# Two single-pass products for the bias tables, and another order of copies, sums and low parts in the first pair of seven products

## What was changed

The biases' matrix is 128 wide instead of 96, and the buckets' table has 128 partitions instead of 96, so that its load grows from 384 to 512 KB. ScalarE copies the biases to a high part (fp32r), VectorE subtracts it for the low part, and VectorE copies the buckets' half of the loaded table into an fp32r tile; these two VectorE operations stand between the output projection's last sum of the first half and its first sum of the second half. The single fp32 product is replaced by two fp32r products. In the first pair of seven products (q = 0) the copies of p1 and p5 come earlier on ScalarE, p5 goes to a place in SBUF, the high and low part of A22 come before those of S3, and VectorE scales the last plain tile before the low part of S2 and adds c_00 before the sums of the next pair.

```diff
+        def p5_home(q):
+            return up_bank(N_PLAIN + q, 1)[:, HS:S] if q else factor_parts[0][:, 5 * HS:6 * HS]
-        bucket = flat_bias[0:96, 2 * S:3 * S]
+        bucket = v_split[:, 0, 1].rearrange('p t f -> p (t f)')
+        rel_hi, rel_lo = v_split[:, 0, 0, 0], v_split[:, 0, 0, 1]
...
-            sp.dma_start(flat_bias[0:96, 2 * S:4 * S], buckets).then_inc(buckets_in, 16)
+            sp.dma_start(flat_bias[:, 2 * S:4 * S], buckets).then_inc(buckets_in, 16)
...   (GpSimd, q == 0: up_low(HI_A22, 0) now ahead of up_low(HI_S3, 0))
...   (TensorE)
-            pe.wait_ge(buckets_in, 16)
-            pe.matmul(TR[0][0:96], pcol("rel_bias")[0:96], bucket, start=True, stop=True).then_inc(tab_mm, 1)
+            pe.wait_ge(const_ready, 4)
+            pe.matmul(TR[0][:], rel_hi, bucket, start=True, stop=False)
+            pe.matmul(TR[0][:], rel_lo, bucket, start=False, stop=True).then_inc(tab_mm, 1)
...   (ScalarE, before the output projection's second half)
+            act.wait_ge(par_in, 16)
+            act.activation(rel_hi, pcol("rel_bias"), ACT.Copy).then_inc(const_ready, 1)
...   (ScalarE, p5_copied)
-                act.wait_ge(conv_2, 2 * (N_PLAIN + q))
+                if q:
+                    act.wait_ge(conv_2, 2 * (N_PLAIN + q))
-                act.activation(up_bank(N_PLAIN + q, 1)[:, HS:S], R5, ACT.Copy).then_inc(up_moved, 1)
+                act.activation(p5_home(q), R5, ACT.Copy).then_inc(up_moved, 1)
...   (ScalarE, loop over q)
                 if q == 0:
+                    p1_copied(0)
                     conv_0_of(i - 1, 1)
+                    p5_copied(0)
                     up_copy(1)
-                    p1_copied(0)
+                    up_high(HI_A22, 0)
                     up_high(HI_S3, 0)
                     silu(i - 1)
-                    up_high(HI_A22, 0)
...
-                p5_copied(q)
+                if q:
+                    p5_copied(q)
...   (VectorE)
             add_half(T_OUT, 6, 0)
             add_half(T_OUT, 7, 0)
+            dve.wait_ge(const_ready, 2)
+            dve.tensor_tensor(rel_lo, pcol("rel_bias"), rel_hi.bitcast(F32), ALU.subtract).then_inc(const_ready, 1)
+            dve.wait_ge(buckets_in, 16)
+            dve.tensor_copy(bucket, flat_bias[:, 2 * S:3 * S]).then_inc(const_ready, 1)
             add_second(T_OUT, 1, "ffn_norm")
...
+            scaled(N_PLAIN - 1, 1)
             up_sum_low(0, HI_S2)
-            scaled(N_PLAIN - 1, 1)
             for q in range(Q_UP):
...
                     conv(i - 1, 1)
+                    c_00(0)
                 if more:
                     up_sum(q + 1, HI_S1)
                     up_sum(q + 1, HI_S3)
                     up_sum(q + 1, HI_S2)
                 if q:
                     conv(i - 1, 1)
-                c_00(q)
+                    c_00(q)
```

More of the change, by code:

```diff
@@ L103 @@
     (k, q + d) for q in range(Q_UP)
-    for k, d in [(COPY, 1)] * (q == 0) + [(HI_S3, 0)] + [(HI_A22, 0)] * (q == 0) +
+    for k, d in [(COPY, 1), (HI_A22, 0)] * (q == 0) + [(HI_S3, 0)] +
     [(k, 1) for k in (HI_A11, HI_S1, HI_A12, HI_S2, HI_S4, HI_A22)] + [(COPY, 2)]
@@ L109 @@
     (k, q + d) for q in range(Q_UP)
-    for k, d in [(HI_S3, 0)] + [(HI_A22, 0)] * (q == 0) + [(k, 1) for k in (HI_A11, HI_A12, HI_S4, HI_A22)] if q + d < Q_UP]
+    for k, d in [(HI_A22, 0)] * (q == 0) + [(HI_S3, 0)] + [(k, 1) for k in (HI_A11, HI_A12, HI_S4, HI_A22)] if q + d < Q_UP]
 UP_LOW_AT = {kq: i + 1 for i, kq in enumerate(UP_LOW)}
@@ L161 @@
                   ("q_norm", 1), ("k_norm", 1), ("subln", 1), ("sinks", 8), ("lam", 256), ("w_glr", 8 * 16),
-                  ("w_alpha", 256), ("rel_bias", 96)]:
+                  ("w_alpha", 256), ("rel_bias", P)]:
     _cols[_name] = (_n, _n + _w)
@@ L790, in _ @@
             for q in range(Q_UP):
-                up_low(HI_S3, q)
                 if q == 0:
                     up_low(HI_A22, 0)
+                up_low(HI_S3, q)
                 if q + 1 < Q_UP:
@@ L2995, in c_1 @@
                 dve.tensor_tensor(u[:, 0:HS], u3_copy, R2, ALU.add).then_inc(product_added, 1)
-                dve.tensor_tensor(u[:, HS:S], u3_copy, u[:, HS:S], ALU.add).then_inc(product_added, 1)
+                dve.tensor_tensor(u[:, HS:S], u3_copy, p5_home(q), ALU.add).then_inc(product_added, 1)
             def f_low(f):
@@ L3638, in _buckets @@
     own = DIL * (np.arange(256) - (P - 1))
-    a = np.zeros((96, 2 * S), np.float32)
+    a = np.zeros((P, 2 * S), np.float32)
     hot, m = one_hot(every), masks(every)
@@ L3748, in _params @@
     put("w_alpha", np.tile(i["w_alpha2"][0], (8, 1)))
-    rel = np.zeros((96, 96), np.float32)
+    rel = np.zeros((P, P), np.float32)
     for b in range(3):
```

## The program it belongs to

```python
x = x + concat([o_gla, o_swa]) @ w_out
h2 = rms_norm(x, ffn_norm)
u = causal_dwconv(h2 @ w_up, conv_w, conv_b)     # D_FF = 2816, twice
a, bval = split(u, 2)
x = x + (silu(a) * bval) @ w_down
...
bias = rel_bias[t5_bucket(rel)]                   # 32 buckets, 16 heads
logits = q @ k + bias
```

## Where the time went without the edit

| | |
|---|---|
| median of 3 runs | 1697.9 us |
| the profiled execution, its own time | 1697.69 us |
| its span | 1695.7 us |
| TensorE busy | 1686.2 us, 99% of the span |
| VectorE, ScalarE, GpSimd busy | 67%, 54%, 60% |
| granted clock, mean | 0.999 of full speed |
| DMA | 99 GB/s, 30.1% of 16 engines |

### One profiled run, no edit

The page is one execution under the profiler, slowest core; times in us unless marked ns, Lnnn a source line. Parts: engine busy times, 40 slices in busy tenths (PEclk is TensorE's granted clock), DMA queues, the critical chain, the costliest instruction groups (busy, mean ns, idle before and its releaser), DMA issues.

```text
span 1695.7 us, 28394 instructions
## 1 busy us (share of the span) xinstructions
PE 1686.2 (99%) x10031; PEld 1460.5 (86%) x10031; DVE 1131.9 (67%) x2242; ACT 908.9 (54%) x1664; POOL 1021.2 (60%) x1071
## 2 busy tenths in 40 slices
PE   9999999999999999999999999999999999999998
PEld 7778889999888888888989898977777889898988
DVE  6875788887411455667767666777777675757576
ACT  5665658777423444335444444656565454535355
POOL 6543688877554443357575756755554666656666
PEclk9999999999999999999999999999999999999999
DMA  5221333332234322223323233232331243333332
GB/s 196 74 69 63 101 111 115 111 100 88 88 99 143 97 69 84 75 87 112 113 88 112 88 112 91 99 125 85 119 106 50 89 136 100 99 94 106 100 100 75
DMA packets 48523, 168.22 MB, mean 99 GB/s; under 512 B 5216, under 2 KB 6512, under 8 KB 48400
## 3 DMA queue, kind: packets, MB, share of 16 engines
q1 hardware_dynamic: 48112, 166.08, 30.1%
q10 hardware_dynamic: 288, 0.53, 0.1%
HBM read 164.35 MB, written 2.24 MB: 98 GB/s over the span
## 4 chain that ended last, share of the span: by engine, by line
PE 97%; DVE 1%; DMA 1%; ACT 0%; POOL 0%; issue 0%; DVEq 0%; ACTq 0%
PE bank L964 19%; PE bank L883 7%; PE bank L882 7%; PE bank L888 7%; PE bank L1733 6%; PE bank L1742 6%; PE bank L1734 6%; PE bank L1307 3%; PE bank L1315 3%; PE bank L1308 3%; PE bank L982 3%; PE bank L988 3%; PE bank L983 3%; PE bank L1366 2%; PE bank L1357 2%; PE bank L1359 2%
## 5 line engine op out<-in xcount | busy, mean ns | idle before, releaser
L642 POOL TENSOR_TENSOR w_lo<-stage,w_hi 128x256 fp32r<-128x256 f32 x648 | 513.4, 825 | 413.9 <-ACT w_hi L1795 214.4
L1795 ACT ACTIVATE w_hi<-stage 128x1024 fp32r<-128x1024 f32 x162 | 170.5, 1053 | 164.9 <-PE bank L964 50.9
L883 PE MATMUL bank<-xn_lo,w_hi 128*128 128x512 f32 x544 | 211.7, 389 | 0.0
L882 PE MATMUL bank<-xn_hi,w_hi 128*128 128x512 f32 x544 | 211.7, 389 | 0.0
L964 PE MATMUL bank<-xn_hi,w_hi 128*128 128x512 f32 x464 | 188.9, 407 | 0.0
L964 PE MATMUL bank<-xn_lo,w_hi 128*128 128x512 f32 x464 | 181.8, 392 | 0.0
L3487 DVE TENSOR_TENSOR x_space<-x_space,bank 128x256 f32<-128x256 f32 (+1 forms) x217 | 96.9, 455 | 86.5 <-PE bank L1742 84.4
L1742 PE MATMUL bank<-arena 128*128 128x256 f32 x896 | 146.6, 283 | 0.0
L888 PE MATMUL bank<-xn_hi,w_lo 128*128 128x512 f32 x544 | 135.0, 389 | 0.0
L1733 PE MATMUL bank<-arena 128*128 128x256 f32 x512 | 128.8, 283 | 0.0
L1734 PE MATMUL bank<-arena 128*128 128x256 f32 x512 | 128.7, 283 | 0.0
(11 more groups left out here) (512 smaller groups left out, 4355.4 us busy)
## 6 DMA issues: line engine op xcount, KB each, us to landing
stage<-weights SPq DMA_DIRECT2D x185, 512.0 KB, 3.5
stage<-pairs SPq DMA_DIRECT2D x48, 512.0 KB, 3.6
prob<-pairs SPq DMA_DIRECT2D x32, 512.0 KB, 3.5
bias<-table SPq DMA_DIRECT2D x11, 896.0 KB, 6.1
xn_raw<-pairs SPq DMA_DIRECT2D x16, 512.0 KB, 4.2
out<-y SPq DMA_DIRECT2D x8, 256.0 KB, 2.3
x_space<-x_in SPq DMA_DIRECT2D x3, 512.0 KB, 7.3
bias<-swa_table SPq DMA_DIRECT2D x4, 256.0 KB, 3.9
```

The costliest lines, as they stand in the source:

```text
L642: ins = nc.gpsimd.tensor_tensor(w_lo[:, p_, ks], stage[:, p_, ks], w_hi[:, p_, ks].bitcast(F32), ALU.subtract)
L882: pe.matmul(G[p_][:], w_hi[:, p_, k], hi[:, k], start=(first and k == ks[0]), stop=False)
L883: mm = pe.matmul(G[p_][:], w_hi[:, p_, k], lo[:, k], start=False, stop=False)
L1795: act.activation(w_hi[:, p_], stage[:, p_], ACT.Copy).then_inc(hi_ready, 1)
```

## On the chip

Change in run time: +0.43%.

The changed kernel takes 1705.09 us (median; 1704.61 to 1705.84), against 1697.9 us before: ratio 1.0043, 95% interval 1.0032 to 1.0054. It is slower by 7.2 us, in the direction forecast but by more than the range allowed. The profiled execution took 1704.61 us with a span of 1702.6 us, 6.9 us more than before.

A forecast was written before the change was run, and what follows sets the result against it. The prediction took TensorE, busy for 99% of the span, to bound the kernel. Its terms, +5.6 +0.4 -1.0 -0.5 = +4.5 us, gave 1702.4 us against 1697.9 us before, range 1700.4 to 1704.8 us.

The forecast's parts named there:

- the direction forecast: Whole kernel: slower by over 0.2%, given a chance of 0.78; within 0.2% had 0.20, faster by over 0.2% had 0.02.
- Main cause: Before the output projection's second half: VectorE waits for the load of the buckets' table and delays TensorE's tile, +5.6 us.
- The length of the stall: Output projection's second half: TensorE's tile can begin only at about 184.0 to 184.7 us, 5.2 to 5.9 us later.
- The clock: TensorE after the wait for the load: no row shows what its clock does; full before, no time put on it.
- The first pair: First seven-product pair: TensorE's stalls before S2 and S4 (0.34 and 0.68 us) shrink to little, about 1.0 us back.
- Two single-pass products in place of the fp32 bias product: Bias product on TensorE: two fp32 passes take 1.02 us, two single-pass products about 0.5 us less.
- VectorE handing on its low parts late: After the delayed output tile: VectorE starts behind TensorE and hands on its low parts some tenths late, +0.4 us.

## Review

### Why the forecast had the right cause and too small a loss

**Main cause, right.** I forecast a loss because the change makes VectorE wait for the load of the buckets' table ahead of the output projection's second half. That is what happened: VectorE sat idle for 6.82 us there, TensorE 4.46 us behind it, for a bank that VectorE had not freed. With the load alone issued some 10 us sooner (167.40 instead of 177.78 us) and all other work kept, the kernel took 1698.12 instead of 1705.09 us. So 7.0 of the 7.2 us lost are this wait and what follows from it. The trace of the changed kernel shows 6.3 us of them (a tile 4.62 us late, 1.64 us at half clock, 0.03 us after it); that execution was the fastest of its five, 0.5 us under their median.

**The length of the stall, sized too long.** I forecast 5.2 to 5.9 us for it, from a load that lands 4.7 us after its issue as before, or later for its larger size, and a copy of 0.7 us. TensorE's tile came 4.62 us late: the 512 KB landed after 4.0 us and the copy took 0.43 us.

**The clock, left out of the sum.** This is the first of two steps that failed. I wrote that no row shows what the clock does after such a stall, and priced it at nothing. It fell to 0.50 of full speed, and from 183.6 to 187.0 us the products lost 1.64 us against full clock. With 18 spare products in the gap the tile began no sooner (183.85 against 183.67 us), the clock stayed at 1.00, and the kernel took 1703.32 instead of 1705.09 us. This was a term missing from the sum. It and the next one together put the time above the range: with only one of them the time would have been about 1703.5 us, and the range ended at 1704.8 us. The Trainium skill ("TensorE: Matmul & The Clock Gate", Part 1) names an idle state at 1.2 GHz and a busy one at 2.4 GHz; the trace agrees (0.50 after the idle stretch, 1.00 before it and from 187 us on).

**The first pair, wrong in sign.** This is the second step that failed. I credited 1.0 us to the first pair of seven products, where ScalarE now copies two results, p1 and p5, earlier. The first pair did gain 1.01 us, but TensorE then met a wait of 1.66 us in the second pair, where no wait was listed before. The fifth product, S4, there needs the copy of p5 into a bank, and that copy needs VectorE's convolution to have left the bank. VectorE, which before was busy for 14.54 of the 16.87 us from the start of the first pair to the end of that convolution, did not come sooner with TensorE. It ended the convolution 17.51 us after that start, 0.64 us later: the changed place of p5 gives one of its sums two operands in SBUF, and the sum took 1.10 instead of 0.42 us. With the reordering alone, on the kernel before, the kernel took 1698.39 us against 1697.89 us. With that sum also reading one operand from PSUM it took 1698.13 us, the sum 0.43 us, and the second pair's wait was 0.99 instead of 1.68 us. These times lie too close together to rank the kernels; in the traces the stretch from the first pair's start to the second pair's S4 took 17.48 us before, 18.09 us with the reordering and 17.43 us with the sum's operand in PSUM. So the earlier copies gain nothing, and the sum with both operands in SBUF costs 0.6 us. What went wrong is that I followed the chain to the end of the first pair only, and took two waits gone as time gained. In the Trainium skill ("SBUF — State Buffer", Who interferes with whom) a VectorE operation with two SBUF inputs contends with a GpSimd operation that reads SBUF, and one with at most one SBUF input, outside the two-port performance modes, does not. The trace is in keeping with it: GpSimd was in an operation with both inputs in SBUF from 269.59 to 270.89 us when the slow sum ran (270.07 to 271.17 us). No run here isolates GpSimd's part.

**The smaller terms.** Two single-pass products in place of the fp32 bias product gained 0.42 us (I said 0.5). VectorE handing on its low parts late cost nothing (I said 0.4): from the stalled tile to the product for the mean square TensorE took 1.67 us longer than before, and the half clock alone explains 1.64 us of it; with the gap filled it took 0.07 us longer. Together: forecast +5.6 +0.4 -1.0 -0.5 = +4.5 us; in the traces +4.62 +1.64 +0.03 -0.42 -1.01 +1.65 = +6.5 us, and 0.3 us more that the profiled execution had lost before the first changed instruction. That the forecast came as near as it did is partly luck: the stall and the late low parts, put 1.4 us too high, covered part of the 3.3 us that the clock and the first pair were put too low.

### What to carry to other kernels

Before a wait for a load is handed from one engine to another, compare the load's landing with the place of the wait in the new engine's order: here the same table was needed at 201 us by TensorE, and at 175 us once VectorE prepared it, and nothing but the issue of the load had to move. A stall on a busy TensorE costs more than its length if the granted clock falls behind it, so price both. A gain from waits removed holds only as far as the next buffer that another engine frees: follow the chain into the next pass, and look at what a buffer moved to another memory does to the operations that read it.

### What the runs showed of the hardware that was not expected

- TensorE's clock, full up to the stall, came back at half after 4.46 us without products (granted clock 0.50 from 183.6 to 187.0 us), and the loss of 1.64 us was over a third of the stall's own length (4.62 us).
- The same table landed sooner on 128 partitions (512 KB in 4.0 us; 4.4 and 4.3 us in two other runs) than on 96 (384 KB in 4.7 us; 4.6 and 4.5 us in two others). These are single executions, and the cause is open.
- A VectorE sum of 128x256 took 0.42 us with one operand in PSUM and 1.10 us with both in SBUF, each beside a running GpSimd operation. The 128x512 copy within SBUF took 0.43 us with GpSimd idle (the changed kernel) and 0.96 us with GpSimd busy throughout (with the load issued early). Whether GpSimd is the reason in either case is not shown.
